# Two turnings moved from TensorE to transposing transfers in a hybrid decoder step

**Profiler page.** How to read it: one execution, slowest core, us unless ns; L and a number is a source line. 1 busy time by engine, 2 the same in 40 slices (tenths; PEclk the granted TensorE clock), 3 DMA queues, 4 the chain that set the end, 5 groups by cost and what they waited for, 6 DMA issues and landing times.

```text
span 902.8 us, 22427 instructions
## 1 busy us (share of the span) xinstructions
PE 881.7 (98%) x9066; PEld 616.0 (68%) x9066; DVE 687.9 (76%) x2223; ACT 383.0 (42%) x1008; POOL 77.5 (9%) x117
## 2 busy tenths in 40 slices
PE   7898999999999999999999999999999999999997
PEld 5884576675858576675858576675858676775775
DVE  5899678868787778868787777868777777876854
ACT  4564543435353443435353433534353533434411
POOL 0041010101010010101010000101010100101200
PEclk7999999999999999999999999999999999999976
DMA  9921002020110202020100202020200102020014
GB/s 376 379 95 71 1 2 94 2 94 1 47 50 1 94 1 95 2 95 1 64 32 6 89 2 95 2 94 1 92 5 25 71 2 94 2 74 25 3 71 155
DMA packets 15687, 56.55 MB, mean 63 GB/s; under 512 B 3746, under 2 KB 5210, under 8 KB 14561
## 3 DMA queue, kind: packets, MB, share of 16 engines
q1 hardware_dynamic: 15296, 55.05, 16.1%
q10 hardware_dynamic: 288, 0.07, 0.0%
HBM read 44.33 MB, written 10.78 MB: 61 GB/s over the span
## 4 chain that ended last, share of the span: by engine, by line
PE 88%; DVE 5%; issue 4%; DMA 2%; ACT 1%; POOL 0%; SPq 0%; POOLq 0%; DVEq 0%
PE bank L575 24%; PE bank L577 23%; PE bank L576 23%; PE bank L766 3%; PE bank L680 3%; PE bank L692 2%; PE bank L815 1%; PE bank L788 1%; PE bank L792 1%; PE bank L629 1%; PE bank L752 1%; DVE w_in_hi_lo L1758 1%; PE bank L803 1%; DMA w_out_hi<-in_w 1%; DMA x_rows<-in_xq 1%
## 5 line engine op out<-in xcount | busy, mean ns | idle before, releaser
L575 PE MATMUL bank<-u_hi,w_in_hi_lo 128*128 128x128 f16 (+1 forms) x1288 | 208.5, 214 | 3.6 <-DVE w_in_hi_lo L1758 2.8
L577 PE MATMUL bank<-u_hi,w_in_hi_lo 128*128 128x128 f16 (+1 forms) x1288 | 208.1, 214 | 0.0
L576 PE MATMUL bank<-u_lo,w_in_hi_lo 128*128 128x128 f16 (+1 forms) x1288 | 208.1, 214 | 0.0
L575 PE MATMUL bank<-w_in_hi_lo,u_hi 128*128 128x512 f16 (+3 forms) x528 | 176.5, 343 | 3.6 <-issue 3.6
L577 PE MATMUL bank<-w_in_hi_lo,u_lo 128*128 128x512 f16 (+3 forms) x528 | 176.5, 342 | 0.0
L576 PE MATMUL bank<-w_in_hi_lo,u_hi 128*128 128x512 f16 (+3 forms) x528 | 176.5, 342 | 0.0
L575 PEld LDWEIGHTS bank<-u_hi,w_in_hi_lo 128*128 128x128 f16 x1288 | 123.8, 98 | 16.3 <-issue 13.0
L576 PEld LDWEIGHTS bank<-u_lo,w_in_hi_lo 128*128 128x128 f16 x1288 | 123.6, 98 | 0.3
L577 PEld LDWEIGHTS bank<-u_hi,w_in_hi_lo 128*128 128x128 f16 x1288 | 123.6, 98 | 0.0
L575 PE MATMUL bank<-w_out_hi,ogT_hi 128*128 128x512 f16 x256 | 98.0, 383 | 0.5 <-DVE ogT_lo L1679 0.5
L576 PE MATMUL bank<-w_out_lo,ogT_hi 128*128 128x512 f16 x256 | 98.0, 383 | 0.0
(11 more groups left out here) (303 smaller groups left out, 1740.2 us busy)
## 6 DMA issues: line engine op xcount, KB each, us to landing
xT<-in_xT SPq DMA_DIRECT2D x16, 512.0 KB, 4.9
x_rows<-in_xq SPq DMA_DIRECT2D x16, 512.0 KB
flex<-in_w SPq DMA_DIRECT2D x4, 2048.0 KB, 10.3
flex<-in_xq SPq DMA_DIRECT2D x16, 512.0 KB, 4.0
out_y<-flex SPq DMA_DIRECT2D x16, 512.0 KB, 2.6
w_out_lo<-in_w SPq DMA_DIRECT2D x2, 2048.0 KB, 12.4
w_out_hi<-in_w SPq DMA_DIRECT2D x1, 2048.0 KB, 10.0
w_out_hi<-in_w SPq DMA_DIRECT2D x1, 1088.0 KB, 7.5
```

The source lines that it names most:

```text
L575: nc.tensor.matmul(out, a_hi, b_hi, start=start and i == 0, stop=False)
L576: nc.tensor.matmul(out, a_hi, b_lo, start=False, stop=False)
L577: mm = nc.tensor.matmul(out, a_lo, b_hi, start=False, stop=stop and i == last)
```

**Starting point.**

| | before |
|---|---|
| time, median of 3 | 902.05 us (901.9 to 904.12) |
| time of the profiled execution | 904.62 us |
| its span | 902.8 us |
| TensorE busy | 881.7 us (98%) |
| VectorE busy | 687.9 us (76%) |
| ScalarE busy | 383.0 us (42%) |
| GpSimd busy | 77.5 us (9%) |
| bytes moved by DMA | 56.55 MB, mean 63 GB/s |
| chain that ended last, TensorE's share | 88% |

**Computes.**

```python
u = _rmsnorm(h, norm_g)
gla, g_gate, (sq, sk, sv), s_gate = _project(u, w_in, w_gate_up, b_gate)
o_gla, S = _gla_branch(*gla, s0, gla_norm)           # S_t = diag(a_t) S_{t-1} + k_t v_t^T, o_t = q_t S_t
o_swa, k_new, v_new = swa_fn(sq, sk, sv)             # softmax over 128 keys and a sink
u = concat([o_gla * silu(g_gate), o_swa * silu(s_gate)])
h = h + einsum('ble,ed->bld', u, w_out)              # then a final _rmsnorm
```

**Patch.** In tiles 1 to 14 the probabilities and the gated rows are split into f16 halves as rows, and turned by transposing transfers that SyncE issues (SBUF to SBUF), straight into the buffers that the matmuls read. Tiles 0 and 15 keep the turning on TensorE. The rows' halves lie in the buffer that the loaded x rows use (`og_rows` in `x_rows`), so the load of x rows for tile t+3 waits for the turned rows of tile t. The broadcast `bc` and the norm that feeds it run three tiles ahead (two before), gqk two tiles ahead and in front of the output projection, and the second softmax scores are followed directly by the leaf scores, which use the two turning banks. The rings become plain lists of what fills them in order.

```diff
+            def turn_rows(t):
+                at_ring.wait_full(sp, "y1", t + -1)
+                for l, (dst, ready) in enumerate(((ogT_hi, (act_o, "hi1")), (ogT_lo, (dve_o, "gsc1")))):
+                    ready[0].wait(sp, ready[1], t)
+                    sp.dma_start(dst[:, :, :], og_rows[:, l], transpose=True).then_inc(og_turned, 16)
+            def turn_prob_rows(t, u):
+                if u >= 2:
+                    pe_pv.wait(sp, f"pv{u - 2}", t)
+                else:
+                    pe_pv.wait(sp, f"pv{u + 2}", t + -1)
+                sp.wait_ge(pr_split, prob_unit(t, u))
+                sp.dma_start(PT[:, u % 2, 0].rearrange("p l h c -> p (l h) c"),
+                             pr16[:, u % 2].rearrange("p l h c -> p (l h c)"), transpose=True).then_inc(pr_turned[u % 2], 16)
...
+                    for u in range(4):
+                        turn_prob_rows(t, u)
+                    if t.n + 3 <= NT:
+                        load_xT(t + 3)
+                    turn_rows(t)
+                    store_y(t + -1)
+                    sp.wait_ge(og_turned, 32 * t.n)
+                    if t.n + 3 <= NT:
+                        load_xq(t + 3)
+                    load_xres(t)
...
                 else:
+                    proj(nxt, "sq", between={0: [(first_scores, t)]})
+                    scores(t, 1)
+                    leaf_scores(t)
                     proj(nxt, "sklow")
                     proj(nxt, "gv", 4)
-                values(t, 0)
-                values(t, 1)
...
+                    values(t, 0)
+                    values(t, 1)
                     proj_rest(nxt, "gv", 4)
...
+                    level_scores(t, "L1", 0)
+                    level_scores(t, "L2", 2)
+                    turn_keys(t)
+                    turn_low(t)
+                    values(t, 2)
+                    values(t, 3)
                 proj(nxt, "gg", 3)
...
-                proj(nxt, "sg", 5)
-                turn_out(t, 0)
-                turn_out(t, 1)
-                proj_rest(nxt, "sg", 5)
-                out_proj(t, 0, 0, 5)
...
+                else:
+                    proj(nxt, "sg")
+                    proj(t + 2, "gqk")
+                    out_proj(t, 0)
+                    out_proj(t, 1, 0, 6)
+                    if t.n + 3 <= NT:
+                        bc(t + 3)
+                    out_proj(t, 1, 6)
...
+            def rows_hi(t, u):
+                if prob_unit(t, u) > 2:
+                    act.wait_ge(pr_turned[u % 2], turned_count(t, u) - 16)
+                act_w.wait(act, f"p{u}", t)
+                nc.scalar.activation(pr16[:, u % 2, 0], PR[:, u % 2], ACT.Identity, scale=P_TOP
+                                     ).then_inc(act_p.sem, 1)
...
+            def split_out(t):
+                dve_o.wait(act, "rscs", t)
+                for g in range(2):
+                    c = slice(g * 512, g * 512 + 512)
+                    nc.scalar.activation(og_rows[:, 0, c], gates[:, c], ACT.Identity, scale=amax[:, 1:2]
+                                         ).then_inc(act_o.sem, 1)
...
+            def rows_lo(t, u):
+                act_p.wait(dve, f"h{u}", t)
+                V.scalar_tensor_tensor(out=pr16[:, u % 2, 1], in0=PR[:, u % 2], scalar=P_TOP, in1=pr16[:, u % 2, 0],
+                                       op0=ALU.mult, op1=ALU.subtract).then_inc(pr_split, 1)
+            def mask_older(t, u):
+                dve.wait_ge(pr_turned[u % 2], turned_count(t, u))
+                V.tensor_tensor(PT[:, u % 2, 1].rearrange("p l h c -> p (l h) c"),
+                                PT[:, u % 2, 0].rearrange("p l h c -> p (l h) c"), bcast(older16[:, :], 1, 4),
+                                ALU.mult).then_inc(dve_p.sem, 1)
```

More of the change, by code:

```diff
@@ L65 @@
 LOG_EXP_SET = "natural_log_exp_and_others"
+SILU_SET = "silu_and_others"
 PREP = [2, 0, 1, 3, 4, 5, 6, 7]
@@ L115 @@
 class Ring:
[L122 to L137, removed]
+    def __init__(self, banks, full, freed, filled):
+        self.banks, self.full, self.freed = banks, full, freed
+        self.filled = [(name, n) for name, n, _ in filled]
+        count = {who: 0 for who in freed}
+        self.place, self.release = {}, {}
+        for i, (name, n, who) in enumerate(filled):
+            count[who] += 1
+            self.place[name, n] = i
+            self.release[name, n] = who, count[who]
@@ L139, in bank @@
     def bank(self, name, t):
-        if self._in_head(t):
-            return self.banks[self.head.index((name, t.off)) % 2]
-        return self.banks[(len(self.order) * t.p + self._index(name, t)) % 2]
+        return self.banks[self.place[name, t.n] % 2]
     def wait_full(self, eng, name, t):
[L145 to L148, removed]
+        eng.wait_ge(self.full, self.place[name, t.n] + 1)
@@ L150, in wait_freed @@
     def wait_freed(self, eng, name, t):
[L152 to L159, removed]
-    def wait_free(self, eng, name, t):
[L163 to L169, removed]
+        who, rank = self.release[name, t.n]
@@ L170, in wait_free, with on_pe @@
+        eng.wait_ge(self.freed[who], rank)
+    def wait_free(self, eng, name, t):
+        i = self.place[name, t.n]
         if i >= 2:
-            self.wait_freed(eng, self._list(t)[i - 2][0], t)
-        else:
-            self.wait_freed(eng, self.order[len(self.order) + i - 2][0], t + -1)
+            before, n = self.filled[i - 2]
+            self.wait_freed(eng, before, Tile(n))
+def on_pe(n):
+    return n in (0, NT - 1)
 def bcast(ap, axis, n):
@@ L246, in hymba_step_kernel @@
         ogT_lo = sb("ogT_lo", [P, DT, P], F16)
-        junk = sb("junk", [P, D], BF16)
+        junk = ogT_hi[:, :, :].rearrange("p d c -> p (d c)").bitcast(BF16)
+        pr16 = sb("win_p_rows_hi_lo", [P, 2, 2, 2, P], F16)
         glT = sb("g_lowT", [RANK, NS])
@@ L313, in hymba_step_kernel @@
         scored = sem("score_scale")
[L314 to L331, removed]
+        reader = {"bc": "dve", "gqk": "act", "sq": "dve", "sklow": "dve", "gv": "act", "gg": "act", "sg": "act"}
@@ new lines, in hymba_step_kernel @@
+        pj_filled = [(u, n, reader[u]) for u, n in (
+            ("bc", 0), ("sklow", 0), ("bc", 1), ("gqk", 0), ("sq", 0), ("sklow", 1), ("gv", 0), ("gqk", 1), ("sq", 1),
+            ("gv", 1), ("gg", 0), ("sg", 0), ("gg", 1), ("sg", 1), ("bc", 2), ("gqk", 2), ("bc", 3))]
+        for n in range(1, NT - 1):
+            pj_filled += [(u, n + ahead, reader[u]) for u, ahead in (
+                ("sq", 1), ("sklow", 1), ("gv", 1), ("gg", 1), ("sg", 1), ("gqk", 2), ("bc", 3)) if n + ahead <= NT]
@@ new lines, in hymba_step_kernel @@
+        pj_filled += [(u, NT, who) for u, who in (
+            ("kt", "act"), ("sklow", "act"), ("low", "act"), ("z", "dve"),
+            ("gates", "act"), ("sq", "act"), ("kv0", "dve"), ("kv1", "dve"), ("sc", "act"),
+            ("kv2", "dve"), ("pT", "dve"), ("kv3", "dve"), ("o", "dve"), ("pv", "dve"), ("ss", "dve"),
+            ("y", "dve"), ("hs", "dve"))]
+        pj = Ring(banks[0:2], sem("proj_full"), {"act": sem("proj_freed_act"), "dve": sem("proj_freed_dve")}, pj_filled)
+        at_ring = Ring(banks[2:4], sem("attn_full"), {"dve": sem("attn_freed_dve")},
+                       [(u, n, "dve") for n in range(NT) for u in (
+                           "s0", "s1", "s2", "s3", "leaf0", "leaf1", "L1", "L2", "y0", "y1")
+                        if on_pe(n) or u not in ("leaf0", "leaf1")])
@@ new lines, in hymba_step_kernel @@
+        tr_filled = []
+        for n in range(NT):
+            if on_pe(n):
+                tr_filled += [(f"pt{u}", n, "dve") for u in range(4)]
+            else:
+                tr_filled += [("leaf0", n, "dve"), ("leaf1", n, "dve")]
+            tr_filled += [("KST", n, "act")]
+            if n < NT - 1:
+                tr_filled += [("glT", n, "act"), ("z", n, "dve"), ("SU", n, "dve")]
+            if on_pe(n):
+                tr_filled += [("og0", n, "dve"), ("og1", n, "dve")]
+        tr_filled += [("SU", NT - 1, "dve")]
@@ L332, in hymba_step_kernel @@
+        tr = Ring(banks[4:6], sem("turn_full"), {"act": sem("turn_freed_act"), "dve": sem("turn_freed_dve")}, tr_filled)
         low_turned = sem("first_low_turned")
@@ L417, in after, with leaf_ring, prob_unit, turned_count @@
             smp[who].wait(eng, name, Tile(0))
+        def leaf_ring(t):
+            return at_ring if on_pe(t.n) else tr
+        def prob_unit(t, u):
+            return 4 * (t.n - 1) + u + 1
+        def turned_count(t, u):
+            return 16 * (2 * (t.n - 1) + u // 2 + 1)
         def s_state(b):
@@ L517, in _, with store_y, load_xres @@
             sp.wait_ge(w_hi_done, 2 * NG)
-            def body(t):
[L520 to L524, removed]
+            def store_y(t):
+                dve_f.wait(sp, "y", t)
+                sp.dma_start(y_d[bass.ds(t.n, 1)].rearrange("a p c -> (a p) c"), xres).then_inc(y_out, 16)
+            def turn_rows(t):
[11 more added lines that the diff above has]
```

(266 more changed lines are left out.)

29 lines of the change are left out of this document (18 added, 11 removed).

**Outcome.** Faster: a run takes 2.5% less time than it did.

The changed kernel takes 879.38 us (median of 4 runs, 878.9 to 880.4) where the kernel before, timed beside it, takes 901.97 us: a ratio of 0.9748, 95% interval 0.9728 to 0.9769. It is 2.5% faster.

What follows compares the result with a forecast made beforehand. TensorE was taken as the bound, busy 10.00 of every 10.00 us; removing 32.5 us of transposes gave a bound from below of about 870 us, and 7 us of waits minus some saved at the seams gave 875 us, range 866 to 897.

Steps and rivals of the forecast that it cites:

- the strongest rival: Whole kernel, both turnings back on TensorE: the new order brings the gain, so 879 to 888 us; no chance given.
- The saving: TensorE, tiles 1 to 14: f32 transposes of probabilities (19.9 us) and gated rows (17.2 us) go, 37.1 x 14/16 = 32.5 us.
- The transfers' latency: Six transposing transfers in each tile (four of 128 KB, two of 256 KB): estimated at 3 to 5 us each.
- The slow case: Transfers of 8 us or more; second probability pair and rows each hold TensorE 2 us per tile: about 925 us; slower 0.17.
- The wait: TensorE, at the second probability pair, turned rows or late row load: half a microsecond in an average tile, 7 us in all.
- the projections, the broadcast and the leaf scores only move: TensorE's work in the new order: these parts change place and nothing is added to TensorE.
- The cover of the rows: Ahead of the output projection: about 13.8 us of TensorE work hides rows landing some 13 us after the state update.
- some saved at the seams: An unsized saving at the seams, taken off the 7 us of waits in the forecast total.

**Why the prediction was right or wrong.**

The main cause of the 2.5% is that the f32 transposes left TensorE. The kernel is bound by that engine; its busy time fell from 881.7 to 849.8 us, and with both turnings put back on TensorE in the changed order the kernel took 903.3 us, as much as before the change (902.5 beside it). The probabilities account for the larger part: with them alone back on TensorE the kernel took 897.5 us, with the rows alone 887.3 us. The first of these runs also rules out the strongest rival, that the new order of the work brings the gain: at an equal mean clock (0.978) the order alone was some 3 us slower than the kernel before.

**The saving, forecast at 32.5 us of TensorE time.** Right: a middle tile lost 2.35 us of TensorE work, 32.9 us in the fourteen tiles, and busy time over the run fell by 31.9, at nearly equal mean clocks (0.975 and 0.974).

**The transfers' latency, forecast at 3 to 5 us each.** Too slow for the 128 KB ones, which landed in 2.4 us (median); the 256 KB ones took 3.2 (median) to 4.9, as forecast. The slow case, transfers of 8 us and more that hold TensorE twice a tile, did not come about: no matmul waited for a turned probability.

**The wait, forecast at half a microsecond in an average tile.** The size came out (0.40 us), but by luck, as the place was wrong. The prediction looked for it where the transfers are used: the turned rows, the second pair of probabilities, the load of three tiles ahead. It is on the next tile's scores, which wait for a PSUM bank that VectorE frees late, since the residual of the second output half comes after the 2.16 us scaling of x for three tiles ahead. It belongs to the new order and not to the transfers: it was there too (5.8 us, 13 waits) with no transposing transfer in the kernel. With the residual put first, TensorE was busy 550.00 of 550.00 us in the middle tiles and the kernel took 870.8 us; 5.4 us of the 8.6 gained show at an equal mean clock (875.0 against 880.4 us at 0.974). The step that failed is that reordering costs nothing: "the projections, the broadcast and the leaf scores only move". The projection gqk had stood between the output projection and the scores, and as it moved ahead of the output projection to cover the rows, the scores no longer came 5.9 us after the output projection's last matmul but 2.1; the broadcast moved into the last quarter of the output projection, so that the scaling behind it on VectorE now falls just where the bank is wanted.

**The cover of the rows, forecast as "hidden, but only just" for all tiles alike.** Right for thirteen tiles (0.9 us to spare in a middle one), wrong for tile 14, where the gqk in front of the output projection is that of 8 tokens and takes 2.6 us instead of 5.4. TensorE waited 2.1 us there, and the granted clock fell to 0.50 in the wait and stayed there for 6.8 us, about 5.0 us in all. With that tile's rows back on TensorE, wait and drop were gone from the profile; the time fell by 2.6 us, as the transposes took 1.1 us again and the clock was lower at the end of the kernel (0.73 against 0.77 from 830 us on).

**The sum.** 875 us were forecast, with 866 to 897 as range, and 879.4 measured. The forecast had 7 us of waits, offset in part by "some saved at the seams"; the idle time of TensorE grew by 7.7 us, so the seams gave nothing that the rows show. That 7 and 7.7 lie so close is luck: 5.8 us are the waits on the scores and 2.1 the one in tile 14, while the forecast had spread its waits over the transfers of every tile, where none came about. What the lower clock after the wait in tile 14 cost, some 2.9 us, was not counted either; it does not show in the total, as the mean clock over the whole run stayed where it was.

The Trainium skill, in "VectorE: DVE Perf Modes", section "Rules for kernel authors", says to turn a 128x128 block on TensorE where PSUM will do as the destination and by DMA otherwise. Here the case goes the other way: PSUM did as the destination, but TensorE was busy 50.35 of 50.39 us in a tile and the transfers had time, so turning by DMA won 24 us over the same order with TensorE's turning (903.3 against 879.4 us).

**What to carry to other kernels.**

Where one engine is busy all the time, work moved off it is worth its whole busy share, even if the other way takes several times as long (four transfers of 2.4 us here for 1.2 us of TensorE's time in a tile), as long as each user of the result has that much other work in front of it. Count that cover in the shortest iteration, not in the middle one: an edge tile with less work in front of the transfer is where it shows. After a reordering, ask on every engine what stands between a bank's last reader and the instruction that wants the bank next; work that moves away from in front of a bank's next user takes that user's cover along. And where the times of two kernels differ by a few microseconds, compare executions of the same mean granted clock: here the kernel with the residual put first took 875.0 us at 0.974 and 869.8 at 0.981.

**What the runs showed of the hardware.**

The transposing transfers go out in small packets. The DMA totals of the changed kernel:

```profile
DMA packets 75747, 71.22 MB, mean 81 GB/s; under 512 B 63807, under 2 KB 65271, under 8 KB 74622
```

Before, 15,687 packets moved 56.55 MB. The 60,060 packets that came with the 14.7 MB of turning are 244 bytes each on average. A 256 KB turning took about as long to land (3.2 us) as a plain 512 KB load (3.3 to 4.2 us). What the core's transfers moved from 451 to 458 us, in 40 slices of 0.175 us, with the two turnings of a tile's rows first and a plain store behind them:

```profile
GB/s 0 0 0 0 0 0 0 0 85 219 221 217 208 208 177 150 133 219 215 301 215 206 171 149 0 1 7 9 10 9 334 374 374 374 398 421 609 71 0 70
```

The Trainium skill, in "Advanced Engine Details and Errata", section "X-Bar Transpose (TRN2)", calls transposing DMAs as fast as regular ones. This trace does not agree: the turnings moved some 130 to 220 GB/s in nearly all of their slices, the plain store 330 to 420 in most of its own. SyncE took 1.2 to 1.3 us to issue each turning, which by itself allows no more than some 200 GB/s; whether the issue or the turning sets the rate is open.

In a wait of 2.1 us on TensorE, behind 2.6 us of 8-column matmuls, the granted clock fell to 0.50 (1.2 GHz) and stayed there for 6.8 us, so that the wait's price was more than twice its length. Three of the profiled kernels had such a wait (2.1, 2.1 and 1.8 us), and each had the drop; with that tile's rows turned on TensorE there was neither. The waits of 0.4 us in the middle tiles left the clock at 1.00.
